# Two-layer encoder step on one core: the sample tokens' expert outputs from gathered V rows, the prompt's 512 columns summed in PSUM across all V groups

### What is the reference?

```python
def peer(h, wq, k1, k2, u, v):                       # h: (tokens, 1024), u and v: (16384, 1024)
    q = (hb @ wq).reshape(PEER_BLOCK, PEER_HEADS, PEER_DQ)
    ...
    v1, i1 = lax.top_k(s1, PEER_TOPK)                # scores against 128 keys, twice
    v2, i2 = lax.top_k(s2, PEER_TOPK)
    ...
    sc, sel = lax.top_k(cand, PEER_TOPK)
    eidx = jnp.take_along_axis(cidx, sel, axis=-1)
    g = jax.nn.softmax(sc, axis=-1)
    act = jax.nn.gelu(jnp.einsum('phkd,pd->phk', u[eidx], hb))
    return jnp.einsum('phk,phkd->pd', g * act, v[eidx])
```

### Which lines change?

The sample columns leave the V products, which become two halves of 256 columns; their 32 tokens x 128 picks are gathered as V rows and activations by indirect DMAs of GpSimd, 32 of each kind for a layer. VectorE sums the weighted rows, two in each of the groups 8 to 23. A product with a folding matrix (8 matmuls a layer) brings the sum back to feature-major form. The sample tile has no gate table any more, and the U stage is shared out anew among the tiles. The prompt's sums stay in PSUM from the first group to the last, all 8 banks being taken by them, so VectorE's additions and the SBUF accumulator go. The places in PSUM for everything else change with it: 544 columns are stored contiguously across two banks, as 256 and 288.

```diff
@@ -37,7 +37,8 @@
 LAYERS = 2
 NP_, NS_ = 512, 32
 T = NP_ + NS_
-HALF = T // 2
+WIDTHS = (NP_ // 2, NP_ // 2 + NS_)
+AT_PS = 256
 DA = 512
 KA = DA // P
 WA, WC = 31, 3
@@ -60,8 +61,11 @@
 QBUF = 4
 SAMPLE = 4
 ROUTE = (SAMPLE, 0, 1, 2, 3)
-SPAN = {SAMPLE: 4, 0: 7, 1: 7, 2: 6, 3: 6}
-TILE_BATCHES = {t: (NS_ if t == SAMPLE else P) // BATCH for t in ROUTE}
+SPAN = {SAMPLE: 2, 0: 7, 1: 7, 2: 7, 3: 7}
+PICKS = NS_ * HEADS * TOPK // P
+V_HOMES = 4
+SUMS_FROM, SUMS_BY = 8, 2
+TILE_BATCHES = {t: 0 if t == SAMPLE else P // BATCH for t in ROUTE}
 NBATCH = sum(TILE_BATCHES.values())
 ADA_SLOTS, IN_SLOTS, OUT_SLOTS, Q_SLOTS = 12, (3, 6), 2, 4
...
@@ -297,6 +307,7 @@
         carrier = sb("carrier", [P, 4])
         arena = sb("arena", [P, 18176])
         taps_home = sb("taps", [P, 2 * P])
+        spare_home = sb("fold", [P, NS_])
 
         def part(at, *shape, dt=F32):
...
@@ -338,6 +349,14 @@
         BG = part(0, KD, T)
         EC = part(4352, KD, EC_W)
         YO = part(13120, KD, EC_W)
+
+        YS = early[:, 0:D]
+        v_home = [ACCF[:, i * D:(i + 1) * D] for i in range(V_HOMES)]
+        own = taps_home[:, :].rearrange("p (a n) -> p a n", a=8)
+        OWN_ACT, OWN_GATE, OWN_W, PART_A, PART_B = (own[:, i, :] for i in range(5))
+        ACT_I, ROW_I = own[:, 5, :].bitcast(U32), own[:, 6, :].bitcast(U32)
+        WHICH = own[:, 7, 0:1]
+        FOLD = spare_home[:, :]
 
         S = part(0, 4, NQ, NKEYS)
         S5 = part(8192, 4, NKEYS)
...
@@ -559,10 +591,10 @@
                     sp.wait_ge(w_ready, body * 8 + (l * NKEYS + 10))
                     sp.wait_ge(g_in, body * 16 + 16 * (l * BODIES + 2))
                     if isinstance(body, int):
-                        dst, src = GB[:, (body % 2) * T * 8:(body % 2 + 1) * T * 8], view[body + 2]
+                        dst, src = GB[:, (body % 2) * NP_ * 8:(body % 2 + 1) * NP_ * 8], view[body + 2][:, 0:NP_ * 8]
                     else:
-                        dst = GB[:, bass.ds((body % 2) * (T * 8), T * 8)]
-                        src = view[bass.ds(body + 2, 1)].rearrange("o p n -> (o p) n")
+                        dst = GB[:, bass.ds((body % 2) * (NP_ * 8), NP_ * 8)]
+                        src = view[bass.ds(body + 2, 1)].rearrange("o p n -> (o p) n")[:, 0:NP_ * 8]
                     sp.dma_start(dst, src).then_inc(g_in, 16)
 
 
...
+            def fold_samples(l):
+
+                u = begin("dve")
+                pe.wait_ge(fold_made, 1)
+                pe.wait_ge(sums_done, PICKS * (l + 1))
+                for k in range(KD):
+                    mm = pe.matmul(ps(u)[:, k * NS_:(k + 1) * NS_], YS[:, k * P:(k + 1) * P], FOLD, start=True, stop=True)
+                mm.then_inc(mm_done, 1)
+
...
                     for n, (pu, ph) in enumerate(PASSES):
                         for half in range(2):
-                            mm = pe.matmul(ps_halves(u)[:, half, :], parts[lane][:, pu, k * 512 + j * P:k * 512 + (j + 1) * P],
-                                           H16[:, k, half, ph, :],
-                                           start=(k == n == 0), stop=(k == KD - 1 and n == 2))
+                            mm = pe.matmul(ps_row(u)[:, COLS[half]], parts[lane][:, pu, k * 512 + j * P:k * 512 + (j + 1) * P],
+                                           h16(k, half, ph), start=(k == n == 0), stop=(k == KD - 1 and n == 2))
...
@@ -821,20 +845,26 @@
                                        start=(n == 0), stop=(n == 1))
                 mm.then_inc(mm_done, 1)
 
-            def v_group(lane, grp):
+            def expert_chunk(lane, grp, c, halves, first=False, last=False):
+
+                i = c // 2
+                for j in range(4):
+                    if c == 0 and 0 in halves:
+                        pe.wait_ge(w_ready, wts.at(j + 1))
+                    for n, (pv, pw) in enumerate(PASSES):
+                        for h in halves:
+                            mm = pe.matmul(ps_expert(i, h)[:, c % 2, :], parts[lane][:, pv, j * D + c * P:j * D + (c + 1) * P],
+                                           WT[:, grp, pw, j, h * MID:(h + 1) * MID],
+                                           start=(first and c % 2 == 0 and j == n == 0), stop=(last and j == 3 and n == 2),
+                                           skip_group_check=True)
+                return mm
+
+            def v_group(lane, first=False):
 
                 pe.wait_ge(split[lane], lanes[lane].at(1))
                 for c in range(KD):
-                    u = begin("dve")
-                    for j in range(4):
-                        if c == 0:
-                            pe.wait_ge(w_ready, wts.at(j + 1))
-                        for n, (pv, pw) in enumerate(PASSES):
-                            for half in range(2):
-                                mm = pe.matmul(ps_halves(u)[:, half, :], parts[lane][:, pv, j * D + c * P:j * D + (c + 1) * P],
-                                               WT[:, grp, pw, j, half * HALF:(half + 1) * HALF],
-                                               start=(j == n == 0), stop=(j == 3 and n == 2))
-                    mm.then_inc(mm_done, 1)
+                    mm = expert_chunk(lane, lane, c, range(2), first)
+                mm.then_inc(v_done, 1)
                 wts.n += 4
                 lanes[lane].n += 1
 
@@ -842,25 +872,21 @@
 
                 split_ready(1)
 
-                def pair(u, i, h):
-
-                    for j in range(4):
-                        if i == h == 0:
-                            pe.wait_ge(w_ready, wts.at(j + 1))
-                        for c in range(2):
-                            at = j * D + (2 * i + c) * P
-                            for n, (pv, pw) in enumerate(PASSES):
-                                mm = pe.matmul(ps_halves(u)[:, c, :], parts[1][:, pv, at:at + P], WT[:, 1, pw, j, COLS[h]],
-                                               start=(j == n == 0), stop=(j == 3 and n == 2))
+                def pair(i, h):
+
+                    u = w.take("dve")
+                    for c in range(2):
+                        mm = expert_chunk(1, 1, 2 * i + c, (h,), last=True)
                     mm.then_inc(mm_done, 1)
+                    last[place(u)] = ("dve", w.dve.at())
 
                 for i in range(4):
-                    pair(begin("dve"), i, 0)
-                pair(begin("dve"), 0, 1)
+                    pair(i, 0)
+                pair(0, 1)
                 half_sums(2 * l + 1, 0, begin("dve"))
-                for i in range(1, 3):
-                    pair(begin("dve"), i, 1)
-                pair(begin("dve"), 3, 1)
+                fold_samples(l)
+                for i in range(1, 4):
+                    pair(i, 1)
                 if l + 1 == LAYERS:
                     half_sums(2 * l + 1, 1, begin("dve"))
                 wts.n += 4
...
@@ -979,12 +1005,10 @@
                         u_block(lane, j)
                     lanes[lane].n += 1
                 drained()
-                with loop(pe, BODIES - 1, *w.steps(dve=16), (lanes[0], 1), (lanes[1], 1), (wts, 8)):
-                    from_turn_before("dve")
-                    for grp in range(2):
-                        v_group(grp, grp)
-                from_turn_before("dve")
-                v_group(0, 0)
+                v_group(0, first=True)
+                with loop(pe, BODIES - 1, (lanes[0], 1), (lanes[1], 1), (wts, 8)):
+                    v_group(1)
+                    v_group(0)
                 last_v_group(l)
 
 
...
                     pool.wait_ge(g_written[s], 16 * (l + 1) * NBATCH // 2)
-                pool.memset(ACCF[:, :], 0.0).then_inc(acc_zero, 1)
+
+                def gather_rows(i):
+
+                    if i >= V_HOMES:
+                        pool.wait_ge(sums_done, PICKS * l + i - V_HOMES + 1)
+                    pool.indirect_dma_start(v_home[i % V_HOMES], None, V.rearrange("l g p (j n) -> (l g p j) n", j=4),
+                                            bass.IndirectOffsetOnAxis(ap=ROW_I[:, i:i + 1], axis=0)).then_inc(v_in[i % V_HOMES], 16)
+
+                for i in range(V_HOMES):
+                    gather_rows(i)
+                for lane in range(2):
+                    pool.wait_ge(act_stored[lane], 16 * (l + 1) * BODIES)
+                for i in range(PICKS):
+                    pool.indirect_dma_start(OWN_ACT[:, i:i + 1], None, act_dram.rearrange("p m (n o) -> (p m n) o", o=1),
+                                            bass.IndirectOffsetOnAxis(ap=ACT_I[:, i:i + 1], axis=0)).then_inc(own_in, 16)
+                for i in range(V_HOMES, PICKS):
+                    gather_rows(i)
 
 
...
+                def own_sum(i):
+
+                    home, by = v_home[i % V_HOMES], OWN_W[:, i:i + 1]
+                    dve.wait_ge(v_in[i % V_HOMES], 16 * (l * (PICKS // V_HOMES) + i // V_HOMES + 1))
+                    if i:
+                        dve.wait_ge(sums_done, PICKS * l + i)
```

(127 more changed lines are left out.)

172 lines of the change are left out of this document (79 added, 93 removed).

### Where does the old version spend its time?

The page is one execution under the profiler, slowest core; times in us unless marked ns, Lnnn a source line. Parts: engine busy times, 40 slices in busy tenths (PEclk is TensorE's granted clock), DMA queues, the critical chain, the costliest instruction groups (busy, mean ns, idle before and its releaser), DMA issues.

```text
span 3636.0 us, 73149 instructions
## 1 busy us (share of the span) xinstructions
PE 3598.7 (99%) x31876; PEld 3018.5 (83%) x31876; DVE 2610.5 (72%) x4124; ACT 1019.2 (28%) x948; POOL 11.9 (0%) x34
## 2 busy tenths in 40 slices
PE   8999999999999999999999999999999999999998
PEld 5588888888888888888888888888888888888887
DVE  5979556566656888888865885575566488888887
ACT  4243334334331111111132433333333311111111
POOL 0000000000000000000000000000000000000000
PEclk9999999999999999999999999999999999999999
DMA  9822436455567444555323224454564765445551
GB/s 376 350 107 77 160 146 232 153 189 195 182 224 276 190 190 190 195 200 199 130 93 108 92 109 154 162 200 172 185 220 154 271 244 199 190 190 194 199 201 38
DMA packets 201131, 667.26 MB, mean 184 GB/s; under 512 B 11984, under 2 KB 157536, under 8 KB 157664
## 3 DMA queue, kind: packets, MB, share of 16 engines
q1 hardware_dynamic: 195504, 663.68, 49.1%
q10 hardware_dynamic: 5392, 0.56, 0.1%
q0 software_dynamic: 32, 0.01, 0.0%
HBM read 514.72 MB, written 149.49 MB: 183 GB/s over the span
## 4 chain that ended last, share of the span: by engine, by line
PE 91%; DVE 5%; DMA 3%; ACT 1%; issue 0%; SPq 0%; DVEq 0%; ACTq 0%
PE PS L834 38%; PE PS L790 37%; PE PS L638 5%; PE PS L820 3%; PE PS L756 3%; PE PS L729 1%; PE PS L626 1%; PE PS L688 1%; DMA arena<-gates_dram 1%; DVE ring L1445 1%; PE PS L853 1%; DMA ring<-whole_w 1%; DMA arena<-act_dram 1%; ACT ring L1040 0%; DVE X L1436 0%; PE PS L769 0%
## 5 line engine op out<-in xcount | busy, mean ns | idle before, releaser
L790 PE MATMUL PS<-X,ring 128*128 128x272 f16 x12288 | 1436.9, 279 | 2.4 <-ACT arena L1236 2.4
L834 PE MATMUL PS<-arena,ring 128*128 128x272 f16 x11904 | 1380.7, 279 | 5.8 <-DVE ring L1445 5.8
L790 PEld LDWEIGHTS PS<-X,ring 128*128 128x128 f16 x12288 | 1198.9, 98 | 221.1 <-issue 2.9
L834 PEld LDWEIGHTS PS<-arena,ring 128*128 128x128 f16 x11904 | 1165.3, 98 | 221.2 <-issue 6.4
L1445 DVE SCALAR_TENSOR_TENSOR ring<-ring 128x4096 f16<-128x4096 f32 x148 | 654.7, 4424 | 544.4 <-ACT ring L1040 535.8
L1040 ACT ACTIVATE ring<-ring 128x4096 f16<-128x4096 f32 x148 | 535.1, 3615 | 1179.3 <-PE PS L834 1141.6
L1879 DVE TENSOR_TENSOR ACC<-PS,ACC 128x544 f32<-128x544 f32 x496 | 351.5, 719 | 205.6 <-PE PS L834 205.6
L1264 ACT ACTIVATE H<-PS 128x544 f32<-128x544 f32 x256 | 159.9, 625 | 976.3 <-PE PS L790 976.3
L1869 DVE TENSOR_TENSOR arena<-arena 128x544 f32<-128x544 f32 x256 | 292.4, 1142 | 48.9 <-DMA arena<-act_dram 48.9
L1873 DVE TENSOR_TENSOR arena<-arena 128x544 f16<-128x544 f32 x256 | 185.8, 726 | 8.7
L756 PE MATMUL PS<-X,ring 128*128 128x272 f16 x1152 | 139.0, 281 | 3.9 <-DVE ring L1445 3.9
(11 more groups left out here) (189 smaller groups left out, 1800.5 us busy)
## 6 DMA issues: line engine op xcount, KB each, us to landing
ring<-U SPq DMA_DIRECT2D x64, 2048.0 KB, 10.5
ring<-V SPq DMA_DIRECT2D x64, 2048.0 KB, 7.6
act_dram<-H SPq DMA_DIRECT2D x64, 1088.0 KB, 5.0
gates_dram<-ACC SPq DMA_DIRECT2D x68, 1024.0 KB, 5.3
arena<-gates_dram SPq DMA_DIRECT2D x32, 2176.0 KB, 9.5
arena<-act_dram SPq DMA_DIRECT2D x64, 1088.0 KB, 5.1
ring<-split_w SPq DMA_DIRECT2D x17, 2048.0 KB, 7.6
arena<-whole_w SPq DMA_DIRECT2D x11, 2048.0 KB, 11.9
```

Source lines behind the costliest of these rows:

```text
L790: mm = pe.matmul(ps_halves(u)[:, half, :], parts[lane][:, pu, k * 512 + j * P:k * 512 + (j + 1) * P], H16[:, k, half, ph, :], start=(k == ...
L834: mm = pe.matmul(ps_halves(u)[:, half, :], parts[lane][:, pv, j * D + c * P:j * D + (c + 1) * P], WT[:, grp, pw, j, half * HALF:(half + 1) ...
```

### How fast was the old version?

| | before |
|---|---|
| median of 3 runs | 3639.9 us |
| span of the profiled execution | 3636.0 us |
| TensorE matmul busy | 3598.7 us (99%) |
| VectorE busy | 2610.5 us (72%) |
| ScalarE busy | 1019.2 us (28%) |
| GpSimd busy | 11.9 us |
| moved by DMA | 667.26 MB, 184 GB/s on average |
| chain that ended last | TensorE 91%, VectorE 5%, DMA 3%, ScalarE 1% |
| of it, V products (L834) and U products (L790) | 38% and 37% |

### What happened to the run time?

New time over old: 0.9771, so faster.

The changed kernel takes 3555.8 us, the median of 4 runs (3552.0 to 3560.7), against 3639.7 us (3636.9 to 3640.7). The ratio is 0.9771, with a 95% interval of 0.9758 to 0.9785: 84 us less.

The account below looks back on a forecast made before the run. TensorE was taken as the V stage's limit, never idle at full clock. Savings of 82, 8 and 2 us less 4 us for folding sum to 88 us, giving 3552 us, between 3538 and 3588 us in 8 of 10 cases.

Parts of the forecast that it names:

- the term forecast: V stage: 12288 products narrowed from 272 to 256 columns lose 6.7 ns each, saving about 82 us.
- The other slope: V stage: pricing 16 columns from the 128-column products, 5.9 ns each, would make the saving 72 us.
- removing VectorE's additions: V stage: claimed to bring nothing by itself, TensorE having been the limit already.
- 15.3 were forecast: V stage: VectorE's weighing, split and two gathered sums take 15.3 us of a 20.9 us group.
- the 1.1 estimated: V stage: VectorE's gathered sums, priced from the split of V, were put at 2.2 us for two.
- The feared wait: V stage: VectorE waiting 9 us for gathered rows in 32 groups gives about 3661 us; chance of slower 0.05.
- The sample's gate products: Sample tile: 128 gate products of 62.7 ns each go, saving 8 us.
- The folding product: Bringing gathered sums back to feature-major form: 16 added small float32 matmuls, costing 4 us.
- the last term: Two ends of the V stages: fewer VectorE steps on the chain, saving perhaps 2 us.

### Why the forecast of 3552 us held, and where its sum was off

The main cause of the gain is that the V products stream 256 columns instead of 272. A weight load of 128 columns goes with each of them, before and after. The forecast started from TensorE as the only limit of the V stage, and that was right: 1729 products in 200 us became 1835, so one went from 115.7 to 109.0 ns, and 12288 times 6.7 ns are 82 us, the term forecast. With the V products alone narrowed by leaving out their last 16 columns, and everything else of the old kernel kept, it took 3556.9 us, 83 us less. The Trainium skill, TensorE: Matmul & The Clock Gate, section "Wait — 56ns, not 53.3ns?", puts back-to-back matmuls at their columns divided by 2.4 GHz plus about 2.5 ns. By that an estimate for 272 and 256 columns is 115.8 and 109.2 ns, and this case's traces agree with 115.7 and 109.0. The other slope that the forecast considered, 5.9 ns for 16 columns, taken from the 128-column gate products, was too low.

The forecast said that removing VectorE's additions would bring nothing by itself. That was right: with the additions cut to 16 of 544 columns, an addition took 173 instead of 719 ns and the kernel 3640.4 us, ratio 1.0002 (0.9993 to 1.0012). Nor were they in the way of the narrower products, as 3556.9 us with all of them shows. What their removal did is free VectorE for the sums of the gathered rows: between 1300 and 1500 us, where every group has two sums, it is busy 145.4 of 200 us. That is 15.2 us of a 20.9 us group, where 15.3 were forecast. Whether VectorE could have carried additions and sums together was not run. One gathered sum took 1.28 us instead of the 1.1 estimated. The feared wait of VectorE for late gathered rows did not come: its trace has no wait ended by a gather, and in the V stage's middle TensorE never idles.

The sample's gate products were forecast at 8 us less. The two U stages, each with the stop up to the first V product, are 4.5 and 3.6 us shorter, 8.1 us together. The folding product was forecast at 4 us and takes 1.7 us in each layer, 3.4 us.

The step that failed is the last term, "at the two ends of the V stages fewer VectorE steps lie on the chain, perhaps 2 us". It has the wrong sign in the profiled execution. At the end of the kernel nothing was gained: from the last V product's start to the end it is 13.1 us before (3622.9 to 3636.0) and 13.2 us after (3545.6 to 3558.8). The old kernel's last V product ends at 3623.2 us, not at 3611 us. At the end of layer 1 a new wait arose. The sums in PSUM are held until VectorE reads them. The next layer's first product takes the place of a pair that VectorE reads only behind the whole norm, and TensorE idles 3.64 us, where it did not idle before. Its granted clock falls and is 0.50 from 1795 to 1799 us, and the 48 products of the next layer take 8.08 us, where they take 5.40 at full clock. With that product put to a place read earlier, both went: the idle time was 0, the 48 products took 5.40 us, and the kernel 3552.1 us (3549.3 to 3554.5).

The start of the V stages is a second place where the term found nothing. The forecast checked the gathers against the middle of the stage, where DMA was busy 51%, and not against its start, where it is busy over 90%. TensorE stops there for 3.33 us (layer 1) and 2.50 us (layer 2) in the kernel before, and for 3.22 and 3.33 us in the changed one. With gathers and sums left out of the changed kernel it stops for 1.37 and 0.71 us, the first V product follows the last U product 1.8 and 2.6 us sooner than with them, and the kernel took 3550.5 us (3549.1 to 3551.1). So the start could have become shorter, and the gathers kept it as long as it was.

The terms against the profiled executions: V width -82, the two U stages with the stops behind them -8.1, folding +3.4, the idle time at the end of layer 1 +3.6, and the 48 products at half clock behind it +2.7. Two more falls of the granted clock, which the profiled execution of the kernel before lacks, are 1.7 us each: behind a stop of 2.00 us in the mixer of layer 2, where 48 products took 7.40 instead of 5.73 us, and at the start of layer 2's V stage, where the clock averages 0.91 over 20 us. Together that is -77, as the spans differ, with each term read to about 1 us. These two falls are not a fixed price of the change. The same stop of 2.00 us was followed by 48 products in 5.74 us in the kernel with the place moved.

The four runs of the changed kernel lie at 3552.0, 3552.5, 3559.1 and 3560.7 us with mean clocks of 0.998, 0.998, 0.995 and 0.995. The forecast of 3552 meets the lower two and misses the median by 4 us. That the clock makes the two levels is argued from these figures and not shown.

### What carries over to other kernels?

Where TensorE is busy without a gap at full clock, price a change first by the columns that it takes off TensorE; work taken off another engine was worth only the room that it made. If accumulators stay in PSUM through a stage, look at the stage's end: list in which order the other engine reads the places and give the next products the one that is read first, since one badly chosen place cost 3.64 us of idle time and a fall of the clock here. Check new traffic against the stage's entry, where loads bunch, and not only against the mean of its middle. And compare a stop in the new trace with the same place in the old one before calling it a cost of the change: the stops at the start of the V stages were there already.

### What did the runs show of the hardware that was not expected?

- The V-stage loads became slower with fewer bytes. The activations are now read as four runs of 2 KB a partition instead of one of 8.5 KB, and the loads are issued at other moments of a group. Their landing went from 5.1 to 12.1 us, and to 9.9 us without the gathers; that of the gates went from 9.5 to 16.3 us, and to 14.0. The narrowed old kernel, with the runs whole, has 5.0 and 9.4 us. Run length and timing were not told apart. None of it reached TensorE in the stage's middle.
- A stop of TensorE of only 3.64 us, after more than 600 us of unbroken work, came with a granted clock of 0.50 from 1795 to 1799 us. It did so in both kernels that had this stop (48 products in 8.08 and 8.20 us), and not in the one without it (5.40 us).
- A stop of 2.00 us at one place in the mixer of layer 2 was followed by 48 products in 7.40 us in the changed kernel and in the one without gathers, and in 5.74 us in the one with the place moved. So the length of a stop alone did not decide it here. Behind stops of 1.56 us the clock did not fall.
- A gather of 128 rows of 4 KB occupied GpSimd for 0.95 us (the median of 64; the mean is 1.40) and landed in 8.2 us. The four issued ahead of the V stage of layer 1, beside its first loads, took 13.8 us.
